# Reordering the score units of an attention and moving the short group of a feed-forward, in two fused transformer layers on one core

### Which function is being tuned?

```python
def attend_block(args):                       # sparse attention, one tile of 128 queries
    ...
    s_c = jnp.einsum('bgrqd,bgnd->bgrqn', qb, kc) - slopes * dist_c
    p_c = masked_softmax(s_c, end_c[None, :] <= t[:, None])
    o_c = jnp.einsum('bgrqn,bgnd->bgrqd', p_c, vc)
    ...
    p_s = masked_softmax(s_s, (pos_s <= t[None, None, :, None])[:, :, None])
    o_s = jnp.einsum('bgrqk,bgqkd->bgrqd', p_s, vs)
    ...
    p_w = masked_softmax(s_w, mask_w)
    o_w = jnp.einsum('bgrqk,bgkd->bgrqd', p_w, vw)
    return gb[..., 0:1] * o_c + gb[..., 1:2] * o_s + gb[..., 2:3] * o_w

    # end of the first layer
    h = rms_norm(x, norm_ffn_pre[l])
    f = (jax.nn.silu(h @ w_ffn_gate[l]) * (h @ w_ffn_up[l])) @ w_ffn_down[l]
    x = x + rms_norm(f, norm_ffn_post[l])
    # start of the second layer
    h = _rmsnorm(x, g_attn)
    p = h @ w_in
```

### What does the change do?

Four edits: the first feed-forward's groups of hidden tiles are 6, 6, 6, 4 instead of 6, 6, 4, 6; the first score of a unit is moved behind the scaling of the unit before and behind the score and the softmax of the compressed keys; one `bring` at the start of the second layer is dropped; and VectorE's wait for the finished gated linear attention ahead of each score is dropped.

```diff
-FFN1_GROUPS = groups_of(D_FF // P, [6, 6, 4, 6])
+FFN1_GROUPS = groups_of(D_FF // P, [6, 6, 6, 4])
...
         for u, (i, b) in enumerate(KEY_UNITS):
-            here = scores(u)
-            next(here)
             if u:
                 self.key_weigh(u - 1)
-            fill(PIECES[0])
             if b == 0:
                 self.cmp_score(i)
                 fill(PIECES[0])
                 self.cmp_softmax(i)
+            here = scores(u)
+            next(here)
+            fill(PIECES[0])
             next(here)
             fill(PIECES[1])
...
         self.down1_late(3)
         finish(glu)
-        self.bring(PACE)
         self.h_from = ("norm", 2)
         next(rows)
         next(rows)
...
     def key_score(self, u, j):
         i, b = KEY_UNITS[u]
         width = P * (i + 1)
-
-        self.wait_ge("og_made", KD)
         if u > 1:
             self.wait_ge("p_turned", NG * KEY_BEFORE[u - 1])
```

### What did one profiled run look like?

One profiled execution on the slowest core, in us unless ns is written; L12 is line 12 of the kernel. 1 busy time (PEld: TensorE's weight loads), 2 busy tenths in 40 slices (PEclk: granted clock), 3 DMA queues, 4 the chain that ended last, 5 costly groups with the idle time before them and its releaser, 6 DMA issues.

```text
span 1589.7 us, 17899 instructions
## 1 busy us (share of the span) xinstructions
PE 1525.5 (96%) x7262; PEld 1221.7 (77%) x7262; DVE 714.8 (45%) x1184; ACT 615.3 (39%) x1136; POOL 135.5 (9%) x73
## 2 busy tenths in 40 slices
PE   6999989999999999999999997989999999999998
PEld 5878769666677778888888886867668988888886
DVE  4454423355541744323323345578654443344343
ACT  7334321366442555221313244444554532233222
POOL 0101110000000201010010101000000101000100
PEclk9999997999999999999999998989999999999999
DMA  6231122011122523222323212221102322233221
GB/s 210 98 106 66 67 106 80 14 41 48 46 67 67 188 91 131 94 93 93 107 80 118 81 53 81 88 84 54 40 27 67 119 93 97 83 99 106 86 73 54
DMA packets 38275, 135.03 MB, mean 85 GB/s; under 512 B 4896, under 2 KB 5280, under 8 KB 37936
## 3 DMA queue, kind: packets, MB, share of 16 engines
q1 hardware_dynamic: 38192, 133.88, 25.3%
HBM read 131.76 MB, written 2.10 MB: 84 GB/s over the span
## 4 chain that ended last, share of the span: by engine, by line
PE 90%; DVE 4%; ACT 3%; issue 1%; DMA 1%; SPq 0%; POOL 0%; DVEq 0%; ACTq 0%
PE bank L1177 13%; PE bank L1178 12%; PE bank L1179 12%; PE bank L1229 9%; PE bank L1231 9%; PE bank L1230 9%; PE bank L1210 3%; PE bank L1212 3%; PE bank L1211 3%; PE bank L1478 2%; PE bank L1400 1%; PE bank L1426 1%; PE bank L1196 1%; PE bank L1335 1%; PE bank L1465 1%
## 5 line engine op out<-in xcount | busy, mean ns | idle before, releaser
L1177 PE MATMUL bank<-h_hi,w_hi 128*128 128x512 f32 x848 | 337.3, 398 | 0.0
L1178 PE MATMUL bank<-h_hi,w_lo 128*128 128x512 f32 x848 | 333.8, 394 | 0.0
L1179 PE MATMUL bank<-h_lo,w_hi 128*128 128x512 f32 x848 | 333.4, 393 | 0.0
L1506 ACT ACTIVATE w_hi<-w_raw 128x1024 fp32r<-128x1024 f32 (+2 forms) x227 | 229.8, 1033 | 255.9 <-PE bank L1231 192.9
L1935 DVE TENSOR_TENSOR w_lo<-w_raw,w_hi 128x1024 fp32r<-128x1024 f32 (+1 forms) x182 | 228.3, 1266 | 191.6 <-ACT w_hi L1506 191.5
L2427 POOL TENSOR_TENSOR w_lo<-w_raw,w_hi 128x1024 fp32r<-128x1024 f32 (+2 forms) x45 | 108.6, 2413 | 1070.2 <-ACT w_hi L1506 1070.2
L1177 PEld LDWEIGHTS bank<-h_hi,w_hi 128*128 128x128 f32 x848 | 161.9, 191 | 37.1 <-issue 2.9
L1179 PEld LDWEIGHTS bank<-h_lo,w_hi 128*128 128x128 f32 x848 | 161.4, 190 | 34.5
L1178 PEld LDWEIGHTS bank<-h_hi,w_lo 128*128 128x128 f32 x848 | 161.6, 191 | 33.0 <-issue 0.2
L1229 PE MATMUL bank<-w_hi,f_hi 128*128 128x512 f32 x432 | 168.2, 389 | 0.0
L1231 PE MATMUL bank<-w_lo,f_hi 128*128 128x512 f32 x432 | 168.1, 389 | 0.0
(11 more groups left out here) (254 smaller groups left out, 2107.0 us busy)
## 6 DMA issues: line engine op xcount, KB each, us to landing
w_raw<-in_wstream SPq DMA_DIRECT2D x224, 512.0 KB, 3.3
x<-in_x SPq DMA_DIRECT2D x8, 512.0 KB, 7.1
w_k<-in_w_k SPq DMA_DIRECT2D x1, 2048.0 KB, 8.6
w_v<-in_w_v SPq DMA_DIRECT2D x1, 2048.0 KB, 9.1
w_raw<-in_wstream SPq DMA_DIRECT2D x8, 256.0 KB, 2.7
out<-acc SPq DMA_DIRECT2D x8, 256.0 KB, 2.1
w_raw<-in_wstream SPq DMA_DIRECT2D x2, 444.0 KB, 4.3
con<-in_constants SPq DMA_DIRECT2D x1, 712.0 KB, 9.8
```

Source lines behind the costliest of these rows:

```text
L1177: self.nc.tensor.matmul(o, hi[:, j, cols], in_hi[:, j, :], start=(j == 0), stop=False)
L1178: self.nc.tensor.matmul(o, lo[:, j, cols], in_hi[:, j, :], start=False, stop=False)
L1179: done = self.nc.tensor.matmul(o, hi[:, j, cols], in_lo[:, j, :], start=False, stop=(j == nk - 1))
L1506: return self.nc.scalar.activation(out, in_, function, **how)
```

### What were the times without the change?

| what | value |
| --- | --- |
| median of 3 runs | 1590.43 us (1589.14 to 1591.47) |
| profiled execution | 1591.47 us, span 1589.7 us |
| TensorE busy | 1525.5 us, 96% |
| VectorE busy | 714.8 us, 45% |
| ScalarE busy | 615.3 us, 39% |
| sparse attention, 285 to 470 us | TensorE 180.09 of 185.00 us, granted clock 1.00 |
| turn of the layers, 925 to 1000 us | TensorE 62.92 of 75.00 us, granted clock 0.91 |

### Did it help?

New time over old: 1.0111, so slower.

| what | before | after |
| --- | --- | --- |
| median | 1590.85 us (1589.14 to 1591.47, 4 runs) | 1608.85 us (1604.71 to 1610.54, 4 runs) |
| ratio | 1 | 1.0111, 95% interval 1.009 to 1.0133 |
| profiled execution | 1591.47 us, span 1589.7 us | 1603.64 us, span 1601.9 us |
| TensorE busy | 1525.5 us | 1526.2 us |
| attention: first score (at 295.82 / 294.40 us) to the product at 509.65 / 524.57 us | 213.83 us | 230.17 us |

The kernel is 1.1% slower. TensorE does the same work (1526.2 against 1525.5 us) and stands still longer.

The account below looks back on a forecast made before the run. TensorE was taken to bound both changed places, so time moves only where it waits. Attention 9.5 us more and feed-forward 7 us less sum to +2.5 us, 1593 us, range 1584 to 1600 us.

Parts of the forecast that it names:

- Both terms of the sum: Sparse attention 9.5 us more; end of the first feed-forward and turn of the layers 7 us less.
- The mechanism in the attention: Sparse attention: first score's maximum queues on VectorE behind softmax and scaling; two pieces, 1.58 us, precede the second score.
- The size of these waits: Sparse attention, behind the softmax: 1 to 1.5 us of new waiting in each of four units, 5 us.
- its 4.0 us of softmax: VectorE in the sparse attention: from adding the distance at 316.11 to the next maximum at 320.08 us.
- three waits of 2 us: Sparse attention: late scaling of the unit before adds about 2 us in second, fourth and sixth unit, 6 us.
- old waits: Sparse attention: an old wait of about 1.5 us goes away.
- The gain at the turn of the layers: First feed-forward's end into the next layer: four freed slots let value chunks be split earlier; net 7 us less.
- The first: Turn of the layers: the 3.97 us wait at 984.52, for the chunks of values, goes.
- the third: Turn of the layers: the 6.49 us wait shortens by about 1 us, with one split less before the late residual.
- The last: Turn of the layers: the shorter row tiles cover the residual chain less, costing 0.5 us.
- the second: Turn of the layers: the slow clock behind the 3.97 us wait goes, about 2.4 us for a dozen products.
- Two edits were worth nothing, as said: Attention: VectorE's dropped wait was already covered, worth nothing; second layer's start: the dropped split does nothing with all slots full.

### Why was the prediction too low?

The main cause of the loss is the new order of the steps in the sparse attention. With that part of the change alone the kernel took 1610.21 us against 1593.73 us, ratio 1.0104, as against 1.0111 for the whole change; with the regrouped feed-forward alone it took 1590.38 us, ratio 0.9976. TensorE's waits for the two score banks, which VectorE frees, rose from 4.7 to 16.9 us, because a unit's first maximum now stands behind the scaling of the unit before in VectorE's queue and, in four of the eight units, behind the softmax of the compressed keys.

**Direction: slower, as said, but 1593 us was forecast, 1600 us was the upper bound, and 1608.85 us was measured.** Both terms of the sum were mis-sized. For the attention +9.5 us were forecast, and the profiles show +17.2 us; for the turn of the layers, from the first feed-forward to the second layer, -7 us were forecast, and they show -0.9 us. The remaining -4.1 us between the two profiles lie outside both terms, 2.3 us of them ahead of the attention, where nothing was changed.

**The mechanism in the attention was right.** The prediction said that the first score's maximum would stand behind the softmax of the compressed keys and behind the scaling on VectorE, and that the two pieces left between the first and the second score would not cover it. The profile after shows the waits just there, and with two more pieces at that point (a piece is about 0.8 us of another dense product) four of them fell from 7.7 us in sum to 1.3 us, and the kernel from 1604.80 to 1599.52 us. The Trainium skill, page "PSUM — Partial Sum Buffer", section "Engine vs sequencer instructions", says that VectorE's queue is strictly first in, first out. The trace agrees: in the second unit the first score's products began at 316.46 us and took 0.49 us, and its maximum began at 319.81 us, with the softmax in between, although VectorE stood idle for 0.48 us ahead of 318.14 us, waiting for ScalarE.

**The size of these waits was too low.** Behind the softmax 1 to 1.5 us in each of four units, 5 us, were forecast; they were 1.28, 1.73, 2.68 and 1.97 us, 7.7 us. One reading made the forecast too high: its 4.0 us of softmax, from 316.11 to 320.08 us, already hold the 0.5 us for adding the distance, which was added once more. What made it too low is the way in which the two moves act together. Where the scaling makes VectorE late for the addition, TensorE stands still ahead of the first score, and the two pieces before it are used up when the softmax begins; only one score and two pieces, about 2.3 us in the second unit, are left to run beside the 4.0 us from the end of the addition to the end of the maxima. With the scaling alone moved back behind the first score, both waits of the second unit were gone, the sixth had 1.11 us instead of 1.03 and 1.97 us, and the fifth 3.30 us in one instead of 0.94 and 2.68 us. In the fifth unit a 0.69 us split of the gated linear attention's output stands between the addition and the softmax as well. For the scaling, three waits of 2 us were forecast; there were five, 1.60, 2.21, 0.94, 1.03 and 0.50 us, 6.3 us. Of old waits 1.8 us went away. The net is 12.2 us, where 9.5 us had been said. A wait of 0.8 us ahead of the attention's first step comes on top, which the sum did not have; what it waits for the profile does not show. With the softmax alone moved back the waits were 10.1 us and the time 1600.38 us; with the scaling alone moved back they were 8.7 us and the time 1598.33 us.

**The slow clock in the attention was not in the sum at all.** From the first score to the same later product the attention took 213.83 us before and 230.17 us after, 16.3 us more, of which the waits are 12.2 us. The remaining 4.1 us go with a granted clock that fell in three windows after and was 1.00 throughout before:

```profile
312.00:322.00 10.00, 6.48 (x38) 4.67 (x39) 7.06 (x28) 4.14 (x12) 0.00 (x0) 0.81 0.17 52
322.00:330.00 8.00, 8.00 (x38) 6.38 (x38) 2.33 (x6) 4.46 (x10) 1.29 (x1) 0.81 0.21 68
410.00:420.00 10.00, 8.03 (x35) 5.94 (x35) 5.80 (x19) 3.62 (x10) 0.00 (x0) 0.83 0.17 52
```

A row gives the window, its length, the busy times of TensorE, its weight loads, VectorE, ScalarE and GpSimd with their instructions, and then the granted clock (0.81, 0.81, 0.83). That the added waits bring all of this is argued and not shown: the clock also fell to 0.66 in one such window of the kernel before with only its feed-forward regrouped, whose attention was left as it was.

**The gain at the turn of the layers did not come.** Forecast were 7 us: 4.0 us for a wait for weight chunks, 2.4 us for the slow clock behind it, 1 us at another wait, and 0.5 us lost because the shorter row tiles cover less. The first and the third came: the wait is gone, and the other fell from 6.49 to 4.90 us. The last was the step that failed, and with it the second, as the slow clock stayed. TensorE now waits 3.87 us ahead of the second transposition of the turn, 8 times the 0.5 us. VectorE and ScalarE work through residual and norm of one token tile in 7.4 to 8.2 us; with six blocks two row tiles of TensorE took 8.2 us (4.08 us each by the times of VectorE's additions), which covered that, and with four blocks they take 5.4 us (worked out from 2.72 us each). Besides, the slots that became free let a weight chunk be split in the middle of it, which by the same 2.72 us makes the second addition about 0.9 us late (an estimate). With the feed-forward alone regrouped the same wait of 3.9 us was there, so the regrouping makes it; which of the two reasons has what share is read from the rows below and was not tested by a run. After the change VectorE shows, for the first token tile:

```profile
950.51 0.69 DVE L1934 TENSOR_TENSOR acc<-acc,bank 128x512 f32<-128x512 f32 x1 [0.34 <-PE bank L1230]
952.94 1.23 DVE L1934 TENSOR_TENSOR w_lo<-w_raw,w_hi 128x1024 fp32r<-128x1024 f32 x1 [1.74 <-ACT w_hi L1505]
954.08 0.68 DVE L1934 TENSOR_TENSOR acc<-acc,bank 128x512 f32<-128x512 f32 x1
```

The residual begins only behind the second addition, at 955.55 us; the second token tile's follows it at once, and ScalarE comes to the first transposition's copy at 969.21 us, although TensorE had begun that transposition at 963.91 us. The second one waits for it until 971.55 us:

```profile
971.55 2.15 PE L1259 MATMUL bank<-con,acc 128*128 128x128 f32 x8 [3.87 <-DVE h_lo L1999]
...
988.66 1.73 PE L1259 MATMUL bank<-con,acc 128*128 128x128 f32 x7 [4.90 <-ACT acc L1505]
```

The slow clock did not go away either, it followed the new waits. With the granted clock at 0.50 TensorE was busy for 2.68 and 4.98 us before, and for 5.35 and 5.34 us after:

```profile
970.10:976.90 6.80, 5.35 (x16) 4.27 (x17) 6.50 (x18) 5.22 (x15) 0.00 (x0) 0.50 0.32 89
987.20:994.00 6.80, 5.34 (x25) 5.37 (x26) 3.52 (x11) 3.65 (x12) 0.00 (x0) 0.50 0.00 0
```

So 2.1 us fewer waits and 3.0 us more work at half rate, which costs about 1.5 us (worked out), leave about 0.6 us; measured were 391.43 us before and 390.49 us after for the whole stretch, a gain of 0.9 us.

**Two edits were worth nothing, as said.** The dropped wait of VectorE for the gated linear attention: with it kept and the unit order changed, the attention took 229.91 us, against 230.17 us without it. The dropped `bring`, a permission to split more weight chunks: no run took it by itself, but the program written out with it put back has the same instructions and waits on every engine, since all eight slots are taken at that point.

**A part of the 18 us is how the clock fell in the runs compared.** The kernel before, in 25 later runs, took from 1586.05 us at a mean granted clock of 0.984 to 1599.93 us at 0.975; in its profile a low clock lies ahead of the attention too, 0.82 from 211 to 285 us. The first four runs of before were low in this range (1589.14 to 1591.47 us). The kernel after, run once more, was 10.3 us above the kernel before (1604.80 against 1594.46 us, ratio 1.0082), where the first comparison gave 18.0 us. The two intervals overlap, from 1.009 to 1.0112; how the 18.0 and the 10.3 us come apart is open.

### What carries over to other kernels?

Where two steps share banks that one in-order engine frees, write down what stands in that engine's queue between them and how many products the other engine has in the meantime; moving one step behind a scaling and a softmax cost 12 us of waits in eight units, and two more pieces of product at the right spot took 6 us of them back. A smaller last group frees buffers, but it also shortens what hides the residual chain behind it: compare the chain of one tile (7.4 to 8.2 us here) with the product time that runs beside it (two row tiles, 8.2 us before, 5.4 us after). Put the waits that a change adds into the sum with an allowance for slow clock behind them, and look at how far the unchanged kernel scatters before a difference of 0.5% is read.

### What did the runs show of the hardware?

Waits of only 1.5 to 3.3 us in an otherwise busy stretch can be followed by a lower granted clock, and need not be. It fell right behind the 2.2 us wait of the attention's fourth unit in four of the five profiles that have that wait (not in the first profile after), behind the 2.0 us wait of the sixth unit in all three that have it, and behind the 3.30 us wait in the run with the scaling moved back; behind waits of 1.49 us it fell in one of the two profiles with an unchanged attention and not in the other. Behind the 2.7 us wait of the fifth unit it stayed at 1.00 in all three profiles that have it, so the length of the last wait alone does not decide. And the same program, without any change, scatters by 0.9%: 25 runs went from 1586.05 to 1599.93 us while their mean granted clock went from 0.984 to 0.975.

VectorE works its queue in order even while it stands idle: in the second unit after the change it waited 0.48 us for ScalarE ahead of 318.14 us, and began the maximum of the first score, whose products had started at 316.46 us and took 0.49 us, only at 319.81 us.
